# Two ring places given back in halves during the first gate product, and half transfers for the last six units of the last four pairs of experts

### What is the reference?

```
logits = (x @ w_router + b_router)                      # 320 tokens, 32 experts
top_v, top_i = lax.top_k(logits, 4); top_w = softmax(top_v)
def expert_block(xb, e):
    g = min(xb @ w_gate[e] + b_gate[e], 7.0)
    u = clip(xb @ w_up[e] + b_up[e], -7.0, 7.0)
    act = g * sigmoid(1.702 * g) * (u + 1.0)
    return act @ w_down[e] + b_down[e]
out = segment_sum(y_rows * row_w, row_tok)
```

### What was edited?

1. A semaphore `part_used` is added. In pair 0's gate product, part p = 0, PE raises it after the step kk = 1, half = 1 of the second expert: half of the part, when the first halves of the two ring places have been read.
2. Units 8 and 9 of pair 0 (which go into those two places) are loaded in halves: SyncE waits for `part_used` 1, issues the two first halves, waits for `exp_used` 2, issues the two second halves. PE waits for those in the middle of the down product of pair 0.
3. Half transfers for k >= 6 now stand in the last four pairs (12 to 15) and no longer in two. For that the turn of pairs 12 and 13 is written out on every engine, and the loop runs turns 3 to 5.
4. `keep_warm(3, 4)` becomes `keep_warm(3, 3)`.

```diff
+SPLIT_TURNS = 2
+SPLIT_PAIRS = 4
...
-    with engine_loop(even, PAIRS // UNROLL - 1) as i:
+    with engine_loop(even, PAIRS // UNROLL - SPLIT_TURNS) as i:
         body(i)
-    body(PAIRS // UNROLL - 1)
+    for i in range(PAIRS // UNROLL - SPLIT_TURNS, PAIRS // UNROLL):
+        body(i)
...
-            def load_split(k, e, slots):
+            def load_split(k, e, slots, behind=None):
...
+                    if behind is not None and part == 0:
+                        sp.wait_ge(exp_used, behind)
...
+                if v == RING:
+                    sp.wait_ge(part_used, 1)
+                    load_split(v, lambda s: s, [exp_slot(0, v + s) for s in range(2)], 2)
+                    continue
...
-            with sp.Fori(1, PAIRS // UNROLL - 1) as i:
+            with sp.Fori(1, PAIRS // UNROLL - SPLIT_TURNS) as i:
...
-            keep_warm(3, 4)
+            keep_warm(3, 3)
...
+                            if part_done and (p, kk, half, c.stop) == (0, 1, 1, P):
+                                last.then_inc(part_used, 1)
...
-                split = isinstance(q, int) and PAIRS - UNROLL <= q < PAIRS
+                split = isinstance(q, int) and PAIRS - SPLIT_PAIRS <= q < PAIRS
```

More of the change, by code:

```diff
@@ L465, in build @@
                              "comb_mm", "comb_added"))
+        part_used = sem("part_used")
         half_mm, act_half, a_tr_half, actT_half, down_half, half_copied = (
@@ L480, in split_count @@
         def split_count(q, k):
-            return 16 * (len(range(k - SPLIT, NF, FS)) + q - (PAIRS - UNROLL) + 1)
+            if q == 0:
+                return 16 * (len(range(k - SPLIT, NF, FS)) + 1)
+            return 16 * (len(range(k - SPLIT, NF, FS)) + q - (PAIRS - SPLIT_PAIRS) + 1 + (RING <= k < RING + 2))
         def exp_slot(j, k):
@@ L544, in _ @@
                 slot = exp_slot(0, v)
+                if v == RING:
+                    sp.wait_ge(part_used, 1)
+                    load_split(v, lambda s: s, [exp_slot(0, v + s) for s in range(2)], 2)
+                    continue
+                if v == RING + 1:
+                    continue
                 if v >= RING:
@@ L574, in _ @@
             sorted_pair(0, 1)
-            with sp.Fori(1, PAIRS // UNROLL - 1) as i:
+            with sp.Fori(1, PAIRS // UNROLL - SPLIT_TURNS) as i:
                 for j in range(UNROLL):
                     sorted_pair(i, j)
-            for j in range(UNROLL):
-                q = PAIRS - UNROLL + j
+            for q in range(PAIRS - SPLIT_PAIRS, PAIRS):
+                j = q % UNROLL
                 es = chosen(sp, q)
@@ L960, in turn_act, with product @@
                 last.then_inc(a_tr, 1)
-            def product(m, bank, rows, loads, slots, widths=(CAP, CAP), between=None, half_done=None, mid=None, q=None):
+            def product(m, bank, rows, loads, slots, widths=(CAP, CAP), between=None, half_done=None, mid=None, q=None, part_done=False):
                 table = b_down if m == 2 else b_in
@@ L983, in product @@
                             mid()
-                        if q is not None and at == CHUNKS and m * PER // 3 + 2 * p >= SPLIT:
+                        if q is not None and at == CHUNKS and (m * PER // 3 + 2 * p == RING if q == 0 else m * PER // 3 + 2 * p >= SPLIT):
                             for s in range(2):
@@ L1020, in pair @@
                 w = (CAP, CAP) if serial else caps(q)
-                split = isinstance(q, int) and PAIRS - UNROLL <= q < PAIRS
-                product(0, 0, X, loads[0:PER // 3], slots[0:PER // 3], w, (lambda: pe.wait_ge(x_ready, 1)) if first else None)
+                split = isinstance(q, int) and PAIRS - SPLIT_PAIRS <= q < PAIRS
+                product(0, 0, X, loads[0:PER // 3], slots[0:PER // 3], w, (lambda: pe.wait_ge(x_ready, 1)) if first else None, part_done=first)
                 if first:
@@ L1045, in pair @@
                 product(2, 4, A, loads[2 * PER // 3:PER], slots[2 * PER // 3:PER], w, later_middle,
-                        q=q if split else None)
+                        q=q if split or first else None)
             def last_pair(slots, loads):
```

### Where does the old version spend its time?

How to read it: one execution, slowest core, us unless ns; L and a number is a source line. 1 busy time by engine, 2 the same in 40 slices (tenths; PEclk the granted TensorE clock), 3 DMA queues, 4 the chain that set the end, 5 groups by cost and what they waited for, 6 DMA issues and landing times.

```text
span 1193.2 us, 15523 instructions
## 1 busy us (share of the span) xinstructions
PE 1144.8 (96%) x6471; PEld 532.9 (45%) x6472; DVE 293.9 (25%) x667; ACT 153.4 (13%) x258; POOL 32.1 (3%) x46
## 2 busy tenths in 40 slices
PE   5999999999999999999999999999999999999995
PEld 2666556554353524243535353434343444434332
DVE  3254422422121213030303031212121212121143
ACT  1442141311000000000101010101010101011002
POOL 1030201000000000000000000000000000000000
PEclk9899999999999999999999999999999999999998
DMA  9574567649999999999999999999999999999992
GB/s 381 226 272 156 221 272 313 263 183 429 417 428 422 428 422 427 426 427 427 425 428 428 427 426 429 429 430 426 429 429 430 427 428 429 430 427 420 429 419 90
DMA packets 38788, 452.67 MB, mean 379 GB/s; under 512 B 4176, under 2 KB 6608, under 8 KB 7632
## 3 DMA queue, kind: packets, MB, share of 16 engines
q1 hardware_dynamic: 37984, 449.31, 89.8%
q0 software_dynamic: 752, 2.60, 0.6%
HBM read 447.99 MB, written 3.91 MB: 379 GB/s over the span
## 4 chain that ended last, share of the span: by engine, by line
PE 76%; DMA 19%; ACT 2%; DVE 1%; issue 1%; SPq 0%; DVEq 0%
PE ps L620 75%; DMA arena<-in_w_exp 18%; ACT arena L1320 1%; DMA arena<-in_w_front 1%; DVE arena L1404 1%; DMA arena<-in_xT 1%; PE ps L1007 0%; SPq L517 0%; PE ps L776 0%; DVE arena L1810 0%; DVE arena L1808 0%; DVE arena L1789 0%; ACT arena L1180 0%; PE ps L797 0%; PE ps L1065 0%
## 5 line engine op out<-in xcount | busy, mean ns | idle before, releaser
L620 PE MATMUL ps<-arena 128*64 128x512 f32 (+10 forms) x6226 | 1115.5, 519 | 37.5 <-DMA arena<-in_w_exp 14.3
L620 PEld LDWEIGHTS ps<-arena 128*64 128x64 f32 (+4 forms) x6226 | 505.4, 147 | 638.4 <-issue 568.4
L1320 ACT ACTIVATE arena<-ps 128x1024 f32<-128x1024 f32 x45 | 44.4, 1021 | 516.4 <-PE ps L620 516.4
L1746 DVE TENSOR_SCALAR arena<-ps 128x1024 f32<-128x1024 f32 x15 | 18.3, 1223 | 266.0 <-PE ps L620 266.0
L1404 DVE TENSOR_TENSOR arena<-arena 128x1024 f32<-128x1024 f32 (+11 forms) x91 | 66.2, 749 | 53.1 <-ACT arena L1328 16.8
L1404 DVE TENSOR_TENSOR arena<-arena,ps 128x320 f32<-128x320 f32 (+2 forms) x116 | 57.0, 494 | 69.2 <-PE ps L620 64.2
L1754 DVE TENSOR_SCALAR arena<-ps 128x1024 f32<-128x1024 f32 x15 | 18.4, 1224 | 183.6 <-PE ps L620 183.6
L1328 ACT ACTIVATE arena<-arena 128x1024 f32<-128x1024 f32 x16 | 16.9, 1057 | 243.8 <-DVE arena L1746 228.3
L1739 DVE COPY arena<-arena 128x64 f32 (+3 forms) x32 | 5.0, 193 | 124.9 <-PE ps L620 124.9
L1404 DVE TENSOR_TENSOR arena<-ps,arena 128x64 f32<-128x64 f32 (+10 forms) x39 | 13.2, 354 | 40.1 <-PE ps L620 35.3
L1732 DVE TENSOR_SCALAR arena<-arena 128x64 f32<-128x64 f32 (+3 forms) x96 | 23.0, 302 | 0.1
(11 more groups left out here) (147 smaller groups left out, 176.2 us busy)
## 6 DMA issues: line engine op xcount, KB each, us to landing
arena<-in_w_exp SPq DMA_DIRECT2D x180, 2048.0 KB, 22.0
arena<-in_w_front SPq DMA_DIRECT2D x38, 1024.0 KB, 9.3
arena<-in_w_exp SPq DMA_DIRECT2D x24, 1024.0 KB, 24.0
arena<-in_s0T SPq DMA_DIRECT2D x1, 2048.0 KB, 15.9
out_ssmsT<-arena POOLq DMA_DIRECT2D x4, 512.0 KB, 5.3
arena<-in_xT SPq DMA_DIRECT2D x1, 1280.0 KB, 6.1
out_yT<-arena SPq DMA_DIRECT2D x4, 320.0 KB, 3.3
arena<-in_vec SPq DMA_DIRECT2D x1, 898.0 KB, 18.7
```

What stands on the lines that cost most here:

```text
L620: return pe.matmul(o, l, r, start=start, stop=stop, skip_group_check=True)
L1320: A(moe[name].rearrange("p (a b) -> p a b", a=2), ps[:, bank:bank + 2, :], ACT.Copy).then_inc(done, 1)
L1746: V.tensor_scalar(halves("g"), blocks(0), LIMIT, None, ALU.min).then_inc(g_ready, 1)
```

### How long did it take before?

| | us |
|---|---|
| median of 3 runs | 1196.75 |
| lowest and highest of them | 1194.54, 1199.53 |
| the profiled execution | 1195.16 |
| its span, first to last instruction | 1193.2 |
| PE busy in it | 1144.8 |
| share of 16 DMA engines taken by the SyncE queue | 89.8% |
| data moved | 452.67 MB |

### What happened to the run time?

The edit hardly moved the run time (+0.24%).

| | kernel before | changed kernel |
|---|---|---|
| median (us) | 1195.53 | 1199.99 |
| lowest to highest | 1194.18 to 1200.52 | 1197.09 to 1202.31 |
| runs | 17 | 17 |
| span of the profiled execution | 1193.2 | 1198.6 |

The ratio is 1.0024 with a 95% interval of 1.0015 to 1.0034, which on 1195.5 us is +2.9 us (1.8 to 4.1). The medians lie further apart, 4.5 us, because nine of the 17 times of the kernel before lie close together between 1194.2 and 1195.6; the means (1196.7 and 1199.7) differ by 3.0.

The account below looks back on a forecast made before the run. The DMA queue sets the pace until unit 3 of pair 15 lands, 63.5 us before the end. Terms -0.3 + 1.1 + 0.2 + 0 = +1.0 us gave 1196.2, or 1197.7 against the median, the forecast; range 1192.8 to 1201.0.

Parts of the forecast that it names:

- What bounds the kernel: Last pair: the end is the landing of unit 3 of pair 15 plus 63.5 us, if PE is not later.
- The early restart: Pair 0, units 8 and 9: queue starts 3.5 us earlier, but only 0.3 us of room at 299 us; -0.3 us.
- the hole: DMA queue at 299 to 302 us: it runs dry and waits, about 3 us.
- the predicted load: Load issued at 299 us behind pair 0's first down-product part: can't move earlier, lands 7.6 us after its issue.
- The rival that the gain is carried through: PE's releases at 299 us don't bind, so up to 3.5 us reach the end: 1194.5 us; chance 0.14.
- The halves: Half loads in pairs 12 and 13: 2% less DMA rate over six units a pair, no gain from PE; +1.1 us.
- The price of a 1 MB transfer in the Trainium skill: Rival for the 24 more half loads: single transfers at 6.15 us, 341 GB/s, 89 us more; chance 0.01.
- The rival that SyncE clogs: Pairs 12 and 13: a half load holds SyncE 6.1 us ahead of whole loads, twice; 1209.9 us; chance 0.04.
- The written-out turn: Pairs 12 and 13: every engine reads new code, lowering the DMA rate; +0.2 us, bounds 0 and +0.9.
- such a fall after 1031 us: Clock fall of 1.7 us makes PE later at last pair's unit 3; halves gain up to 1.7 us; chance 0.10.
- The warming: Ahead of the first gather: one matmul less, PE idles 0.87 us instead of 0.61, off the path; 0 us.

### Why was the prediction right, and where it was off?

**What bounds the kernel** was right. In the changed kernel unit 3 of the last pair lands, PE waits for it, and the end follows 63.7 us later, as the prediction's 63.5 said. Where a fall of the clock makes PE the later one, it is 65. One reading is off without bearing on the sum: PE's longest wait from 239 to 560 us is 0.6 us, for VectorE ahead of the first gather, and not 0.3.

**The early restart: -0.3 us** was right in size and in mechanism. The restart came 3.4 us earlier, the hole opened ahead of the predicted load, 2.0 and 2.4 us wide in the changed kernel and 2.6 with the early return alone (3.2 had been said; in the changed kernel unit 10 landed 9.2 us after its issue at 269.4, 1.6 later than on an empty queue, for a reason that stays open, and this took up that much of the hole), and the load behind it lies where it lay. The rival that the gain is carried through falls with the second landing of 66.0 us and with the ratio of the early return alone, which allows 0.7 us at most. Holding the restart back, +7.8 us, shows that the same place does cost when it is late.

**The halves: +1.1 us** for two pairs was right in size: 0.46 us a pair over 8 pairs, 0.9 for two. The price of a 1 MB transfer in the Trainium skill ("DMA: Bandwidth & Descriptors", Bandwidth; its table is of transfers issued from GpSimd, and a half of 1 MB just meets its rule) doesn't hold for these loads, which SyncE issues and which stand queued: they run at 419 to 422 GB/s against some 429. The rival that SyncE clogs falls too: a half load of pair 12 held SyncE for 4.6 us in the changed kernel, at 967.3, and the whole loads of pair 13 behind it still landed 4.9 us apart.

**The written-out turn: +0.2 us** is the term that failed. Alone it measured +3.2 us (1.4 to 4.9). I had priced code by its share in the DMA rate, which gave at most 0.9 us, and had looked at the queue only. The profiles show two parts: 1.2 to 1.5 us on the queue, nearly all of it one late load, and 1.5 to 2.3 us in PE (65.4 us at the end against 63.1 to 63.9), because a wait that was 2.0 us became 3.4 and the clock fell behind it, in the last 160 us, where PE has nothing to spare. The prediction had named such a fall after 1031 us as a rival that would turn the halves into time; it had not seen that the written-out turn itself brings it on. That the fetches of code are what delays the loads has two supports: the edit that adds them adds a late load in both profiles (fetch at 1026 and landing at 1028, then 1027 and 1030), and late loads stand nearly nowhere else in fourteen profiles. It is not shown why one in ten of the loads that a fetch meets is late and the others are not; the dose of two turns doesn't bear out a cost per fetch. The Trainium skill's page "Runtime: NRT & Kernel Launch" (Instruction fetch mechanics) says that a taken branch to code outside the window at hand breaks the sequential prefetch, and gives this as one reason why kernels prefer full unrolling. Here the runs show the reverse for a kernel that saturates its DMA queue: four or five fetches more, and a loss.

**The warming: 0** was right; 0.9998.

The parts as measured alone (warming -0.2, early return +1.0, halves with the turn +3.2) add up to +4.0, within the intervals of some 1.7 us to both sides of each the +2.9 of the change. The changed kernel's own profiles give the same sum: 2.1 to 2.5 us on the queue behind unit 0 of pair 12 (0.9 for the halves, the rest for the code), nothing in PE in the first profile and 1.5 us in the second, and nothing from the early return (696.8 us without the fall at the gather, 698.6 with it, as without an early return). The halves with the turn cost no more than the turn alone, 1.0027 both, though halves cost 0.9 us on the queue. The traces suggest why: with halves the long wait of pair 13 is split or shortened (1.64 and 0.81 us in the changed kernel, 0.63 and 1.64 in the kernel with halves over four pairs and no early return, where the turn alone has 3.4), and no fall comes there. One came in pair 14 instead in two of the three profiles with halves, at 1086 us. How often it comes stays open. The forecast was 1.9 us too low, and inside its range, which was wide enough (1192.8 to 1201.0 us) to hold this error.

**What stays open.** The first gather starts at 239.7 and 240.0 us in the two profiles of the kernel before and at 241.4 to 245.8 in the others, also in the one that differs by a single warming matmul behind the front. The total of that one (0.9998) speaks for chance, but two profiles can't settle it.

### What carries over to other kernels?

When a queue stops and restarts, look for the next place at which it is nearly empty before counting an earlier restart as a gain: there the landing time of the load is its issue time plus the time on an empty queue. Price an edit of the loop structure as an edit of its own, also where it is only the carrier of another one, and look in the trace for single late loads beside the code fetches, which a mean rate hides. And where a wait stands ahead of a stretch without spare time, a microsecond more of waiting can cost twice, once itself and once by the clock.

### What did the runs show of the hardware that was not expected?

In pair 13 a wait of PE of 2.0 us was followed by no fall of the clock in both profiles of the kernel before, and waits of 3.4, 3.6 and 2.30 us at the same place were followed by one, as was a wait of 2.65 us in pair 14. The length of the wait alone doesn't decide it: after 2.0 us at 914 us the clock did fall in the kernel before, and after 2.70 us at 977 us it didn't in the kernel with two turns written out. A 2 MB load cut into two 1 MB halves costs 0.08 us of queue time (6 units a pair, 0.46 us), as long as the queue is full. About one in ten of the 2 MB and 1 MB loads that a code fetch meets lands 0.8 to 1.6 us late (33 of 313), and hardly any other. And a kernel whose DMA queue has no gap in its last 850 us lost 3 us when one more turn of two pairs was written out rather than looped.
